# Modulation by VectorE: weight pieces multiplied by the conditions and added up there, TensorE left with the sum over partitions

## The chip, the cores and the metric

The kernel runs on one core of a Trainium2 chip. The time is device microseconds of one execution. Three executions of the kernel before took 2509.3 to 2510.86 us, median 2510.45. A profile is one more execution, with its own time.

## The reference

Two small transformer blocks run one after the other, all in float32. Block 1 (256 tokens, width 1024, two layers) has in each layer a retention and stick-breaking sub-layer and a gated feed-forward sub-layer. Block 2 (two layers) works on block 1's output and on a context of 256 more tokens, and has in each layer a feed-forward, a mixing and a second feed-forward sub-layer. What matters here is how block 2 gets its modulation: nine vectors of width 1024 per layer and stream, which shift, scale and gate the input and output of its three sub-layers.

```python
sc = jax.nn.silu(c)          # (1, 1024), the tokens' condition
scc = jax.nn.silu(c_ctx)     # (1024,), the context's condition
for l in range(DEPTH):       # w_mod[l] is 1024 x 9216
    mod_x = (sc @ w_mod[l] + b_mod[l]).reshape(b_, N_MOD, 1, D_MODEL)
    mod_h = (scc @ w_mod[l] + b_mod[l]).reshape(N_MOD, 1, D_MODEL)
...
adaln_in  = rmsnorm(s, g_pre) * (1 + scale) + shift
adaln_out = s + weight * gate * rmsnorm(y, g_post)
```

In the last layer the context only gives keys and values to the mixing sub-layer. So of its nine vectors the context needs the first five alone.

## The kernel before, in words

**Sub-layers.** The list SUBS holds ten, numbered in order of time: 0 and 2 are retention, 1 and 3 the feed-forward of block 1, 4, 5 and 6 the first layer of block 2 (feed-forward, mix, feed-forward), 7, 8 and 9 its second layer. Each has a wide part (input times weights, in chunks of 512 columns, four weight units to a chunk) and a tall part (hidden rows times weights). A feed-forward sub-layer has 11 chunks, so 44 wide and 22 tall units; retention has 7 chunks, so 28 wide units. `u_wide` and `u_tall` are the numbers of the first unit of either part.

**A weight unit** is 128 x 1024 floats, 512 KB. SP loads it into a ring of four (`load_main`), ScalarE casts it to a high part (`whi`, L1102), VectorE subtracts that from it for a low part (`wlo`, L1663, in `split_lo`), and TensorE multiplies by both (`mm`, L588). ScalarE may cast unit u only when TensorE is done with unit u-4.

**Passes.** In block 1 a chunk is two passes over its four units, LEAD with the first 128 tokens and TRAIL with the others; one unit in one pass is six matmuls. In block 2's sub-layers of four tiles the chunks after the first go "across": one pass with 24 matmuls for each unit.

**The gate rows.** In block 1's feed-forward sub-layers VectorE forms for each chunk and stream a gate row (`hrow`, L1912, in `gates`), and TensorE transposes it (L647, `gate_transposes`). VectorE's program order is: TRAIL gate row of chunk c-1, LEAD gate row of chunk c, the four splits of chunk c+1, and so on. TensorE transposes the TRAIL row of chunk c-1 after the second LEAD unit of chunk c. Across chunks have no transposes: ScalarE writes `pgate`, and VectorE multiplies two products a chunk (`hid`, L1957, in `pair_out`), the first ahead of the chunk's fourth split.

**Retention.** VectorE's work between splits (`attention1`) is tied to chunks: score rows at chunk 2, `softplus` at 3, exponents at 4, and at 6 statistics, decay products (L2018) and norms. TensorE's later scores wait for the decay products.

**Modulation.** The 2 x 9216 columns are 36 chunks of 512, in nine groups of four. For each group TensorE works through eight steps k of 128 rows each: four matmuls, one for each chunk of the group, with the two conditions (in a stationary tile `cstat` of 32 columns) against 128 x 512 of the weights (`mraw`). The four lie in four column strips of the array, in PSUM bank 2. The steps are hosted by other work: step k comes behind every other unit of sub-layers 1 (two groups), 3 (two), 4 (two), 6 (two) and 7 (one). After the eighth, VectorE copies the bank to `mrow` (L1671), TensorE turns it into columns (four matmuls with `sel`), and VectorE adds the bias into `modT` (L1679). Both VectorE steps are called from `split_lo` some units later. Before block 2's sub-layers `sub_columns` makes the scale and gate columns from `modT`, and POOL spreads the gate columns to rows (`gain_rows`).

**Memory.** `mraw` holds two steps of 1 MB in the region that the mixers use for `prob`, `ws` and `wmask`. The context is loaded into `x` tiles 2 and 3 in sub-layer 0, and wanted at the end of sub-layer 3.

Of the kernel before, what the change touches and what calls it, by code (L numbers as in the profile page):

```python
# [7 lines left out]
F32 = mybir.dt.float32  # L8
# [144 lines left out]
def mod_plan():  # L153


    after, rows_at, cols_at = {}, {}, {}
    g = 0
# [7 lines left out]
    return after, rows_at, cols_at  # L165


QUADS_AFTER, ROWS_AT, COLS_AT = mod_plan()
N_QUADS = len(QUADS_AFTER)
QUAD_UNIT = {q: u for u, q in QUADS_AFTER.items()}  # L170
assert N_QUADS == 2 * MOD_CHUNKS * DEPTH
N_Q4 = 48

# [62 lines left out]
def build(nc, a, out):  # L236
    ctx = ExitStack()
    with ctx:  # L238
# [78 lines left out]
        sel = sb("sel", [P, 8])  # L317
        cstat = sb("cstat", [P, KD, 32])
        modT = sb("modT", [P, DEPTH, N_MOD * KD, 2])
# [40 lines left out]
        raw_landed = [sem(f"raw_landed{i}") for i in range(RING)]  # L360
        mraw_landed = [sem(f"mraw_landed{i}") for i in range(2)]
        ws_landed = sem("ws_landed")
# [6 lines left out]
        unit_done = sem("unit_done")  # L369
        mod_used = sem("mod_used")  # L370
        mod_rows = sem("mod_rows")
# [58 lines left out]
        gains = nc.dram_tensor("gains", (2, D), F32).ap()  # L430
        n_consts, n_small, n_late, n_block2 = 2, 3, 4, 5

        LATE_AT = {6: ("cs1", cs1), 8: ("tri", tri), 9: ("future", future), 12: ("rmask", rmask)}
        BLOCK2_AT = {20: ("bmod", bmod), 22: ("cs2", cs2), 23: ("post", post), 24: ("bcol", bcol)}
        block = ctx.enter_context(nc.Block())


# [78 lines left out]
        def _(sp):  # L516
# [4 lines left out]

            def load_mod(q):
                if q >= 2:
                    sp.wait_ge(mod_used, q - 1)
                g, k = q // KD, q % KD
                chunks = a["w_mod"].rearrange("(c u) p n -> c u p n", u=4)[4 * g:4 * g + 4, k // 2]
                src = chunks[:, :, CH * (k % 2):CH * (k % 2) + CH].rearrange("c p n -> p c n")
                sp.dma_start(mraw[:, q % 2, :, :], src).then_inc(mraw_landed[q % 2], 16)

            def load_mods(u):  # L530
                after_mix = SUBS[6]["u_wide"] + 4
                if u == after_mix:

                    sp.wait_ge(a_split, SUBS[6]["a0"])
                    load_mod(N_Q4)
                    load_mod(N_Q4 + 1)
                for q in range(2, N_QUADS):
                    if q not in (N_Q4, N_Q4 + 1) and QUAD_UNIT[q - 2] + 2 * RING == u:
                        load_mod(q)

# [17 lines left out]
            for u in range(RING, N_UNITS):  # L558
                load_main(u, u % RING)
                if u in LATE_AT:  # L560
                    name, dst = LATE_AT[u]
                    constant(name, dst, late_landed)
                if u in BLOCK2_AT:
                    name, dst = BLOCK2_AT[u]
                    constant(name, dst, block2_landed)
                if u == 30:
                    sp.dma_start(x[:, 2:4, :], a["ctx"].rearrange("b (t p) d -> p (b t) d", p=P)).then_inc(block2_landed, 16)
                if u in (26, 27):
# [14 lines left out]
        def _(pe):  # L583
# [30 lines left out]

            def mod_step(q):
                g, k = q // KD, q % KD
                pe.wait_ge(mraw_landed[q % 2], 16 * (q // 2 + 1))
                if q == 0:
                    pe.wait_ge(c_split, 1)
                if k == 0 and g:  # L620
                    pe.wait_ge(mod_rows, g)
                for j in range(4):
                    last = mm(ps[32 * j:32 * j + 32, 2 * BANK:3 * BANK], cstat[:, k, :], mraw[:, q % 2, j, :],
                              k == 0, k == KD - 1)
                last.then_inc(mod_used, 1)

# [8 lines left out]
            def modulation(u):  # L635
                if u in QUADS_AFTER:
                    mod_step(QUADS_AFTER[u])
                if u in COLS_AT:
                    mod_columns(COLS_AT[u])
# [102 lines left out]
            def tall_pass(s, nxt, g, st):  # L742
# [20 lines left out]
                for k, which in turns:  # L763
# [29 lines left out]
                    if len(tiles) - 1 in which:  # L793
                        last.then_inc(unit_done, 1)
                    if g == 0 and st == LEAD and s["kind"] == "ffn" and not across(s) and k == (0 if len(tiles) == 2 else 1):
                        gate_transposes(s, s["chunks"] - 1, TRAIL)
# [291 lines left out]
        def _(act):  # L1088
# [131 lines left out]
            def turn(s, nxt, st):  # L1220
# [19 lines left out]
                elif s["i"] == 2 * DEPTH - 1:  # L1240
                    if st == LEAD:
                        act.wait_ge(block2_landed, 16 * n_block2)
# [409 lines left out]
        def _(dve):  # L1652
# [7 lines left out]
            def split_lo(u):  # L1660
                slot = u % RING
                dve.wait_ge(hi_done, u + 1)
                nc.vector.tensor_tensor(wlo[:, slot, :], raw[:, slot, :], whi[:, slot, :].bitcast(F32),  # L1663
                                        ALU.subtract).then_inc(w_split, 1)
                modulation(u - RING - 1)

            def mod_rows_out(g):
                dve.wait_ge(mod_used, KD * (g + 1))
                if g:
                    dve.wait_ge(mod_cols, g)  # L1670
                nc.vector.tensor_copy(mrow[:, :], bank(2)).then_inc(mod_rows, 1)  # L1671

            def mod_out(g):
# [3 lines left out]
                for j in range(4):  # L1677
                    l, c = divmod(4 * g + j, MOD_CHUNKS)
                    last = nc.vector.tensor_tensor(modT[:, l, 4 * c:4 * c + 4, :], src[:, :, 2 * j:2 * j + 2],  # L1679
# [3 lines left out]
            def modulation(u):  # L1683
                if u in ROWS_AT:
                    mod_rows_out(ROWS_AT[u])
                if u in COLS_AT:
                    mod_out(COLS_AT[u])

            def mean_square(t):
# [605 lines left out]
            def mixer2(s):  # L2295
# [53 lines left out]
                dve.wait_ge(mixT_act, n["mixT"])  # L2349

            def sub_columns(s):

                l, j = s["l"], s["j"]
                weight = 1.0 if j == 1 else 0.5
                streams = s["tt"] // 2
# [3 lines left out]
                for st in range(streams):  # L2359
                    gt = modT[:, l, (3 * j + 2) * KD:(3 * j + 3) * KD, st]  # L2360
                    last = nc.vector.scalar_tensor_tensor(gcol[:, st, :], gt, weight, post[:, c_post(l, j), :], ALU.mult, ALU.mult)
                if j == 1:
# [7 lines left out]
            dve.sem_inc(gate_done, LEAD4)  # L2370
            nc.vector.memset(cstat[:, :, :], 0.0).then_inc(dve_link, 1)
            n["link"] += 1
            nc.vector.memset(ones[:, :], 1.0)
# [9 lines left out]
            dve.wait_ge(c_silu, 1)  # L2383
            nc.vector.tensor_copy(cstat[:, :, 0:2], cT[:, :, :])
            nc.vector.tensor_copy(sel[:, :].rearrange("p (j t) -> p j t", j=4),
# [26 lines left out]
        def _(pool):  # L2412
# [16 lines left out]
            def gain_rows(s):  # L2429
# [73 lines left out]
            for i, s in enumerate(SUBS):  # L2503
# [6 lines left out]
                if s["kind"] == "mix":  # L2510
                    pool.wait_ge(mod_used, N_Q4 if s["l"] == 0 else N_QUADS)
                    pool.dma_start(ws[:, :, :], a["ws"][s["l"]]).then_inc(ws_landed, 16)
# [128 lines left out]
```

## Time and profile before

| | |
|---|---|
| median of three executions | 2510.45 us |
| the profiled execution's own time | 2511.7 us |
| its span, first to last instruction | 2509.5 us |
| mean granted TensorE clock | 0.987 |
| issues of `mraw` loads: count, size, median landing | 72, 1024 KB, 6.6 us |
| issues of weight unit loads: count, size, median landing | 524, 512 KB, 3.4 us |
| HBM read | 361.35 MB |

All times in rows are microseconds from the start of the span, unless marked ns. A matmul's record is longer than the step to the next one, since matmuls are pipelined, so starts are what to compare. The page names an instruction by its line in the kernel, and what it writes and reads by the program's names.

### The profile page before, as it was taken

What the parts mean: (1) busy time and instruction counts of PE and PEld (TensorE: products, weight loads), DVE (VectorE), ACT (ScalarE), POOL (GpSimd) and SP (SyncE); (2) the same over time, 40 slices, a digit from 0 to 9 for tenths busy, and PEclk for the clock granted to TensorE, in tenths of its full rate; (3) what the DMA queues carried; (4) which work ended last, traced back from release to release, by engine and by line L of the source; (5) the groups of instructions that cost most, each with busy time, mean ns of one, the idle gap of its engine ahead of it and who ended that gap; (6) DMA issues with size and microseconds to landing.
All of it is one profiled execution on the core that took longest, in us unless ns stands there. A gap on an engine that the chain in (4) does not pass through costs nothing. (4 is left out here: it accounts for less than half of the span.)

```text
span 2509.5 us, 29213 instructions
## 1 busy us (share of the span) xinstructions
PE 2418.1 (96%) x11296; PEld 1902.9 (76%) x11296; DVE 1144.3 (46%) x1900; ACT 1021.5 (41%) x1766; POOL 164.2 (7%) x205
## 2 busy tenths in 40 slices
PE   8999999999999999999989999999999999997998
PEld 6776777766877778877677777887778887766777
DVE  5654455644552223363656222335323335456455
ACT  6443446543542222354545222234322234445444
POOL 1200003000010000013001000000000000310000
PEclk9999999999999999999989999999999999999999
DMA  6558654478545532323103554322442222322554
GB/s 212 188 185 293 236 175 164 138 261 292 194 138 185 175 134 91 103 69 125 43 26 109 193 176 168 109 85 92 161 142 93 100 86 92 115 70 76 181 187 143
DMA packets 118728, 364.34 MB, mean 145 GB/s; under 512 B 11072, under 2 KB 11712, under 8 KB 118592
## 3 DMA queue, kind: packets, MB, share of 16 engines
q1 hardware_dynamic: 116336, 355.62, 41.2%
q0 software_dynamic: 2256, 6.86, 0.9%
q8 instruction: 91, 1.49, 0.2%
q14 instruction: 45, 0.37, 0.1%
HBM read 361.35 MB, written 1.09 MB: 144 GB/s over the span
## 5 line engine op out<-in xcount | busy, mean ns | idle before, releaser
L1663 DVE TENSOR_TENSOR wlo<-raw,whi 128x1024 fp32r<-128x1024 f32 x524 | 644.2, 1234 | 732.4 <-ACT whi L1102 728.3
L1102 ACT CAST whi<-raw 128x1024 fp32r<-128x1024 f32 x524 | 548.2, 1050 | 618.2 <-PE ps L588 607.9
L588 PE MATMUL ps<-whi,xhi 128*128 128x512 f32 x1136 | 470.3, 414 | 25.9 <-ACT fbuf L1132 14.3
L588 PE MATMUL ps<-whi,xlo 128*128 128x512 f32 x1136 | 449.9, 396 | 0.0
L588 PE MATMUL ps<-wlo,xhi 128*128 128x512 f32 x1136 | 448.8, 395 | 0.0
L588 PE MATMUL ps<-whi,ahi 128*128 128x512 f32 x952 | 374.5, 393 | 7.6 <-DVE alo L1924 5.0
L588 PE MATMUL ps<-xhi,whi 128*128 128x512 f32 x960 | 378.9, 395 | 0.0
L588 PE MATMUL ps<-xhi,wlo 128*128 128x512 f32 x960 | 373.8, 389 | 0.0
L588 PE MATMUL ps<-xlo,whi 128*128 128x512 f32 x960 | 373.6, 389 | 0.0
L588 PE MATMUL ps<-whi,alo 128*128 128x512 f32 x952 | 371.8, 391 | 0.0
L588 PE MATMUL ps<-wlo,ahi 128*128 128x512 f32 x952 | 371.6, 390 | 0.0
L588 PEld LDWEIGHTS ps<-whi,xhi 128*128 128x128 f32 x1136 | 217.6, 192 | 99.3 <-issue 46.5
L588 PEld LDWEIGHTS ps<-whi,xlo 128*128 128x128 f32 x1136 | 216.7, 191 | 48.7
L588 PEld LDWEIGHTS ps<-wlo,xhi 128*128 128x128 f32 x1136 | 218.1, 192 | 39.3
L588 PEld LDWEIGHTS ps<-xhi,whi 128*128 128x128 f32 x960 | 180.2, 188 | 67.6 <-issue 31.9
L588 PEld LDWEIGHTS ps<-whi,ahi 128*128 128x128 f32 x952 | 179.4, 188 | 47.0 <-ACT proj L1330 4.8
L588 PEld LDWEIGHTS ps<-xhi,wlo 128*128 128x128 f32 x960 | 180.2, 188 | 38.3
L588 PEld LDWEIGHTS ps<-whi,alo 128*128 128x128 f32 x952 | 179.4, 188 | 37.9
L588 PEld LDWEIGHTS ps<-xlo,whi 128*128 128x128 f32 x960 | 180.3, 188 | 36.0
L588 PEld LDWEIGHTS ps<-wlo,ahi 128*128 128x128 f32 x952 | 179.7, 189 | 36.4
L1116 ACT CAST ahi<-hid 128x128 fp32r<-128x128 f32 (+1 forms) x264 | 86.4, 350 | 203.7 <-PE ps L588 203.6
L2423 POOL TENSOR_TENSOR rstd<-ms,mhalf 128x1 f32<-128x1 f32 (+1 forms) x55 | 38.7, 704 | 1946.4 <-DVE ms L1824 1319.5
(163 smaller groups left out, 1660.8 us busy)
## 6 DMA issues: line engine op xcount, KB each, us to landing
raw<-in_w SPq DMA_DIRECT2D x524, 512.0 KB, 3.4
mraw<-in_w_mod SPq DMA_DIRECT2D x72, 1024.0 KB, 6.6
grow<-gains POOLq DMA_DIRECT2D x11, 512.0 KB, 5.8
x<-in_x SPq DMA_DIRECT2D x2, 512.0 KB, 5.2
x<-in_ctx SPq DMA_DIRECT2D x1, 1024.0 KB, 7.7
out<-x SPq DMA_DIRECT2D x2, 512.0 KB, 2.6
rmask<-in_rmask SPq DMA_DIRECT2D x1, 768.0 KB, 5.2
ws<-in_ws POOLq DMA_DIRECT2D x2, 256.0 KB, 7.4
```

What stands on the lines that cost most here:

```text
L588: return nc.tensor.matmul(o, lhsT, rhs, start=start, stop=stop, skip_group_check=True)
L1102: nc.scalar.copy(whi[:, slot, :], raw[:, slot, :]).then_inc(hi_done, 1)
L1116: nc.scalar.copy(ahi[:, w * aslot:w * aslot + w], src[:, row, P * tiles[0]:P * tiles[0] + w]).then_inc(a_hi_done, 1)
L1663: nc.vector.tensor_tensor(wlo[:, slot, :], raw[:, slot, :], whi[:, slot, :].bitcast(F32), ALU.subtract).then_inc(w_split, 1)
L2423: nc.gpsimd.tensor_tensor(rstd[:, m0:m], ms[:, m0:m], mhalf[:, m0:m], ALU.pow).then_inc(rstd_ready, 1)
```

## The change

The two conditions no longer go through TensorE with the weights. The columns of `cT` are used by VectorE as scalars for each partition: a piece of the weights (128 x 2 chunks x 512, 512 KB; 16 to a group) is multiplied by one condition's scalars and added to an accumulator (`macc`), then by the other's. TensorE only sums the accumulators over the 128 partitions, with a stationary tile that has a single column of ones for each condition (`unit_col`), once for each group. Groups 7 and 8, which the context does not need, are done for the tokens alone.

The hosts differ as well: sub-layer 1 has group 0, sub-layer 2 group 8, sub-layer 3 group 1, and sub-layers 4, 6 and 7 have two each (2 and 3, 4 and 5, 6 and 7). In 1 and 3 a piece follows the split of every third unit from offset 4 on, so up to offset 49, which is in the tall part. In 2, 4, 6 and 7 a piece follows every unit of the host's stretches. `macc` lies in `rows`, which block 1's feed-forward sub-layers do not use meanwhile; the accumulator of group 8 lies in `x` tiles 2 and 3, so the context is loaded later (`CTX_AT` is unit 16 of sub-layer 3). Group 4 holds the gate of sub-layer 6, and is now ready only within that sub-layer: its gate columns are formed there, and POOL waits for them.

```diff
 def mod_plan():
-    for i, groups in ((1, 2), (3, 2), (4, 2), (6, 2), (7, 1)):
-        for j in range(groups):
-            first = SUBS[i]["u_wide"] + 4 + 16 * j
-            for k in range(KD):
-                after[first + 2 * k] = KD * g + k
-            rows_at[first + 14], cols_at[first + 18] = g, g
-            g += 1
+    def host(g, i, first, step, ctx=True):
+        u0 = SUBS[i]["u_wide"]
+        if i == 2:
+            pieces.extend(u0 + u for u in (*range(8, 16), *range(20, 28)))
+            summed = SUBS[3]["u_wide"] + 1
+        else:
+            pieces.extend(u0 + first + step * p for p in range(2 * KD))
+            summed = pieces[-1] - (2 if step == 1 else 1)
+        sum_at[summed] = cols_at[summed + 4] = len(groups)
+        groups.append((g, ctx))
+
+    host(0, 1, 4, 3)
+    host(8, 2, 8, 1, ctx=False)
+    host(1, 3, 4, 3)
+    for i, g in ((4, 2), (6, 4), (7, 6)):
+        host(g, i, 4, 1)
+        host(g + 1, i, 20, 1, ctx=g + 1 < 7)
...
-        mraw = at("mraw", [P, 2, 4, CH], F32, r_m)
+        mraw = at("mraw", [P, 4, 2, CH], F32, r_m)
+        macc = at("macc", [P, 2, 4, CH], F32, places["rows"])
+        macc_r = at("macc_r", [P, 1, 4, CH], F32, places["x"] + 8192)
...
             def load_mod(p):
+                if p >= 4:
+                    sp.wait_ge(mod_added, p - 3)
...
             def load_mods(u):
-                after_mix = SUBS[6]["u_wide"] + 4
-                if u == after_mix:
+                if u == SUBS[6]["u_wide"] + 2:
                     sp.wait_ge(a_split, SUBS[6]["a0"])
-                    load_mod(N_Q4)
-                    load_mod(N_Q4 + 1)
...
+                    for p in range(N_P4, N_P4 + 4):
+                        load_mod(p)
+                for p in range(4, N_PIECES):
+                    if p not in range(N_P4, N_P4 + 4) and PIECE_UNIT[p - 4] + RING + 1 == u:
+                        load_mod(p)
...
-                if u == 30:
-                    sp.dma_start(x[:, 2:4, :], a["ctx"].rearrange("b (t p) d -> p (b t) d", p=P)).then_inc(block2_landed, 16)
+                if u == CTX_AT:
+                    sp.wait_ge(mod_summed, 2)
+                    sp.dma_start(x[:, 2:4, :], a["ctx"].rearrange("b (t p) d -> p (b t) d", p=P)).then_inc(ctx_landed, 16)
...
-            def mod_step(q):
+            def mod_sum(q):
+                parts = 2 if GROUPS[q][1] else 1
+                pe.wait_ge(mod_added, 2 * KD * (q + 1))
...
+                for i in range(parts):
+                    for j in range(4):
+                        last = mm(ps[32 * j:32 * j + 32, 2 * BANK:3 * BANK], unit_col[:, i, :], accumulator(q)[:, i, j, :],
+                                  i == 0, i == parts - 1)
+                last.then_inc(mod_summed, 1)
...
             def split_lo(u):
...
                 modulation(u - RING - 1)
+                if u in PIECE_AFTER:
+                    mod_piece(PIECE_AFTER[u])
+
+            def mod_piece(p):
+                q, k, half = p // (2 * KD), p % (2 * KD) // 2, p % 2
+                dve.wait_ge(mraw_landed[p % 4], 16 * (p // 4 + 1))
+                piece = mraw[:, p % 4, :, :]
+                if k:
+                    dve.wait_ge(mod_added, p - 1)
+                elif q:
+                    dve.wait_ge(mod_summed, q)
+                for i in range(2 if GROUPS[q][1] else 1):
+                    acc = accumulator(q)[:, i, 2 * half:2 * half + 2, :]
+                    if k:
+                        last = nc.vector.scalar_tensor_tensor(acc, piece, cT[:, k, i:i + 1], acc, ALU.mult, ALU.add)
+                    else:
+                        last = nc.vector.tensor_scalar(acc, piece, cT[:, k, i:i + 1], None, ALU.mult)
+                last.then_inc(mod_added, 1)
...
             def modulation(u):
...
                 if u in COLS_AT:
                     mod_out(COLS_AT[u])
+                    if COLS_AT[u] == LATE_GATE:
+                        dve.wait_ge(mod_taken, LATE_GATE + 1)
+                        gate_columns(SUBS[6]).then_inc(gate_ready, 1)
...
             def gain_rows(s):
                 pool.wait_ge(cols_ready, n["cols"])
+                if s["i"] == 6:
+                    pool.wait_ge(gate_ready, 1)
```

## Rows read from the trace of the kernel before

**Rows 1.** The page's busy time of each engine, with its share of the span.
```profile
PE 2418.1 (96%) x11296; PEld 1902.9 (76%) x11296; DVE 1144.3 (46%) x1900; ACT 1021.5 (41%) x1766; POOL 164.2 (7%) x205
```
**Rows 2.** Timeline, VectorE then TensorE, at a chunk's end: start, us, idle before.
```profile
277.43 0.68 DVE L1671 COPY mrow<-ps 128x512 f32<-128x512 f32 x1
278.03 0.47 DVE L1912 SCALAR_TENSOR_TENSOR hrow<-ps,rstd,sgate 128x256 f32<-128x256 f32 x1
...
278.56 0.44 PE L647 MATMUL ps<-ident,hrow 128*128 128x128 f32 x2 [0.65 <-DVE hrow L1912]
```
**Rows 3.** Groups of instructions: busy us, mean ns of one, idle before them.
```profile
L588 PE MATMUL ps<-mraw,cstat 128*32 128x512 f32 x576 | 76.7, 605 | 0.0
...
L1832 DVE SCALAR_TENSOR_TENSOR x<-rows,rstd,x 128x1024 f32<-128x1024 f32 x20 | 25.6, 1281 | 5.2 <-POOL rstd L2423 5.0 <-issue 0.2
...
L1704 DVE TENSOR_SCALAR rows<-x,rstd 128x1024 f32<-128x1024 f32 x22 | 16.5, 752 | 10.1 <-POOL rstd L2423 10.1
```
**Rows 4.** Timeline of VectorE in sub-layer 4: first gate product of four chunks.
```profile
912.70 0.69 DVE L1957 TENSOR_TENSOR hid<-pgate,ps 128x512 f32<-128x512 f32 x1 [3.64 <-ACT pgate L1297]
...
936.91 0.69 DVE L1957 TENSOR_TENSOR hid<-pgate,ps 128x512 f32<-128x512 f32 x1 [3.63 <-ACT pgate L1297]
...
959.57 0.69 DVE L1957 TENSOR_TENSOR hid<-pgate,ps 128x512 f32<-128x512 f32 x1 [3.31 <-ACT pgate L1297]
...
981.33 0.69 DVE L1957 TENSOR_TENSOR hid<-pgate,ps 128x512 f32<-128x512 f32 x1 [2.40 <-ACT pgate L1297]
```
**Rows 5.** Timeline of TensorE: a modulation step in sub-layer 1 and the next matmul.
```profile
167.53 1.06 PE L588 MATMUL ps<-mraw,cstat 128*32 128x512 f32 x8
168.53 0.50 PE L588 MATMUL ps<-whi,xhi 128*128 128x512 f32 x1
```
**Rows 6.** Timeline of VectorE in sub-layer 3's first chunk, without modulation work.
```profile
505.19 2.59 DVE L1663 TENSOR_TENSOR wlo<-raw,whi 128x1024 fp32r<-128x1024 f32 x2 [1.39 <-ACT whi L1102]
508.16 1.22 DVE L1663 TENSOR_TENSOR wlo<-raw,whi 128x1024 fp32r<-128x1024 f32 x1 [0.37 <-ACT whi L1102]
509.55 1.23 DVE L1663 TENSOR_TENSOR wlo<-raw,whi 128x1024 fp32r<-128x1024 f32 x1 [0.16 <-ACT whi L1102]
510.69 0.48 DVE L1912 SCALAR_TENSOR_TENSOR hrow<-ps,rstd,sgate 128x256 f32<-128x256 f32 x1
```
**Rows 7.** Timeline of VectorE, then TensorE, in sub-layer 2 (chunks 3 and 6).
```profile
403.51 4.63 DVE L1663 TENSOR_TENSOR wlo<-raw,whi 128x1024 fp32r<-128x1024 f32 x4 [2.10 <-ACT whi L1102]
...
445.03 4.63 DVE L1663 TENSOR_TENSOR wlo<-raw,whi 128x1024 fp32r<-128x1024 f32 x4 [9.17 <-ACT whi L1102]
...
452.21 0.55 DVE L2018 TENSOR_TENSOR wts<-ps,rmask 128x384 f32<-128x384 f32 x1
...
406.29 0.39 PE L588 MATMUL ps<-whi,xhi 128*128 128x512 f32 x1
...
455.61 0.82 PE L588 MATMUL ps<-qkT 128*128 128x256 f32 x4
```
**Rows 8.** Timeline of VectorE where sub-layer 4's across chunks begin.
```profile
756.53 2.36 DVE L1663 TENSOR_TENSOR wlo<-raw,whi 128x1024 fp32r<-128x1024 f32 x2 [10.98 <-ACT whi L1102]
...
766.55 0.69 DVE L1957 TENSOR_TENSOR hid<-pgate,ps 128x512 f32<-128x512 f32 x1 [3.63 <-ACT pgate L1297]
```
**Rows 9.** Timeline of TensorE: long waits, first and last of ten, then of seven.
```profile
70.31 0.50 PE L588 MATMUL ps<-es,tri 128*128 128x256 f32 x1 [2.03 <-DVE zs L2027]
...
2300.45 0.33 PE L611 MATMUL ps<-ident,rows 128*128 128x128 f32 x1 [2.58 <-DVE rows L1704]
...
723.84 0.48 PE L611 MATMUL ps<-ident,rows 128*128 128x128 f32 x1 [3.34 <-DVE rows L1704]
...
2314.84 0.47 PE L611 MATMUL ps<-ident,rows 128*128 128x128 f32 x1 [5.86 <-DVE rows L1704]
```
**Rows 10.** Two stretches after such waits: busy us by engine; PEclk is the granted clock.
```profile
70.60:74.00 3.40, 3.40 (x11) 2.83 (x10) 0.59 (x2) 1.11 (x3) 3.06 (x4) 0.50 0.77 275
2300.50:2303.90 3.40, 2.43 (x14) 1.82 (x14) 2.50 (x6) 2.33 (x7) 0.00 (x0) 1.00 0.40 140
```

More of the change, by code:

```diff
@@ L153, in mod_plan @@
 def mod_plan():
-    after, rows_at, cols_at = {}, {}, {}
-    g = 0
-    for i, groups in ((1, 2), (3, 2), (4, 2), (6, 2), (7, 1)):
-        for j in range(groups):
-            first = SUBS[i]["u_wide"] + 4 + 16 * j
-            for k in range(KD):
-                after[first + 2 * k] = KD * g + k
-            rows_at[first + 14], cols_at[first + 18] = g, g
-            g += 1
[L165 to L172, printed above, removed]
+    groups, pieces, sum_at, cols_at = [], [], {}, {}
+    def host(g, i, first, step, ctx=True):
[14 more added lines that the diff above has]
+        host(g + 1, i, 20, 1, ctx=g + 1 < 7)
+    return groups, pieces, sum_at, cols_at
+GROUPS, PIECE_UNIT, SUM_AT, COLS_AT = mod_plan()
+PIECE_AFTER = {u: p for p, u in enumerate(PIECE_UNIT)}
+N_PIECES = len(PIECE_UNIT)
+assert sorted(g for g, _ in GROUPS) == list(range(2 * MOD_CHUNKS * DEPTH // KD)) and len(PIECE_AFTER) == N_PIECES
+N_P4 = 80
+LATE_GATE = [g for g, _ in GROUPS].index(4)
 def weight_units():
@@ L317, in build @@
         sel = sb("sel", [P, 8])
-        cstat = sb("cstat", [P, KD, 32])
+        unit_col = sb("unit_col", [P, 2, 32])
         modT = sb("modT", [P, DEPTH, N_MOD * KD, 2])
@@ L360, in build @@
         raw_landed = [sem(f"raw_landed{i}") for i in range(RING)]
-        mraw_landed = [sem(f"mraw_landed{i}") for i in range(2)]
+        mraw_landed = [sem(f"mraw_landed{i}") for i in range(4)]
         ws_landed = sem("ws_landed")
@@ L369, in build @@
         unit_done = sem("unit_done")
-        mod_used = sem("mod_used")
+        mod_added = sem("mod_added")
+        mod_summed = sem("mod_summed")
+        gate_ready = sem("gate_ready")
+        ctx_landed = sem("ctx_landed")
         mod_rows = sem("mod_rows")
@@ L520, in load_main, with load_mod @@
                 sp.dma_start(raw[:, slot, :], a["w"][WEIGHTS[u]]).then_inc(raw_landed[slot], 16)
[L522 to L526, printed above, removed]
+            def load_mod(p):
+                if p >= 4:
+                    sp.wait_ge(mod_added, p - 3)
+                k, half = p % (2 * KD) // 2, p % 2
+                c0 = 4 * GROUPS[p // (2 * KD)][0] + 2 * half
+                chunks = a["w_mod"].rearrange("(c u) p n -> c u p n", u=4)[c0:c0 + 2, k // 2]
                 src = chunks[:, :, CH * (k % 2):CH * (k % 2) + CH].rearrange("c p n -> p c n")
-                sp.dma_start(mraw[:, q % 2, :, :], src).then_inc(mraw_landed[q % 2], 16)
+                sp.dma_start(mraw[:, p % 4, :, :], src).then_inc(mraw_landed[p % 4], 16)
             def load_mods(u):
-                after_mix = SUBS[6]["u_wide"] + 4
-                if u == after_mix:
+                if u == SUBS[6]["u_wide"] + 2:
                     sp.wait_ge(a_split, SUBS[6]["a0"])
-                    load_mod(N_Q4)
-                    load_mod(N_Q4 + 1)
-                for q in range(2, N_QUADS):
-                    if q not in (N_Q4, N_Q4 + 1) and QUAD_UNIT[q - 2] + 2 * RING == u:
-                        load_mod(q)
+                    for p in range(N_P4, N_P4 + 4):
[3 more added lines that the diff above has]
+                        load_mod(p)
             def constant(name, dst, sem_, broadcast=False):
@@ L613, in transposes_in @@
                             ins.then_inc(tr_ready, 1)
-            def mod_step(q):
-                g, k = q // KD, q % KD
-                pe.wait_ge(mraw_landed[q % 2], 16 * (q // 2 + 1))
+            def mod_sum(q):
+                parts = 2 if GROUPS[q][1] else 1
+                pe.wait_ge(mod_added, 2 * KD * (q + 1))
                 if q == 0:
                     pe.wait_ge(c_split, 1)
[L620 to L625, printed above, removed]
+                else:
+                    pe.wait_ge(mod_rows, q)
+                for i in range(parts):
[3 more added lines that the diff above has]
+                last.then_inc(mod_summed, 1)
             def mod_columns(g):
@@ L794, in tall_pass @@
                         last.then_inc(unit_done, 1)
+                    if st == TRAIL and s["tt"] == 2:
+                        modulation(unit)
                     if g == 0 and st == LEAD and s["kind"] == "ffn" and not across(s) and k == (0 if len(tiles) == 2 else 1):
@@ L2349, in mixer2, with gate_columns @@
                 dve.wait_ge(mixT_act, n["mixT"])
+            def gate_columns(s):
+                l, j = s["l"], s["j"]
+                weight = 1.0 if j == 1 else 0.5
+                for st in range(s["tt"] // 2):
+                    gt = modT[:, l, (3 * j + 2) * KD:(3 * j + 3) * KD, st]
+                    last = nc.vector.scalar_tensor_tensor(gcol[:, st, :], gt, weight, post[:, c_post(l, j), :], ALU.mult, ALU.mult)
+                return last
             def sub_columns(s):
                 l, j = s["l"], s["j"]
-                weight = 1.0 if j == 1 else 0.5
-                streams = s["tt"] // 2
                 for st in range(s["tw"] // 2):
@@ L2358, in sub_columns @@
                     last = nc.vector.scalar_tensor_tensor(acol[:, st, :], sc, 1.0, cols[:, c_pre(l, j), :], ALU.add, ALU.mult)
-                for st in range(streams):
-                    gt = modT[:, l, (3 * j + 2) * KD:(3 * j + 3) * KD, st]
-                    last = nc.vector.scalar_tensor_tensor(gcol[:, st, :], gt, weight, post[:, c_post(l, j), :], ALU.mult, ALU.mult)
+                if s["i"] != 6:
+                    last = gate_columns(s)
                 if j == 1:
@@ L2370, in _ @@
             dve.sem_inc(gate_done, LEAD4)
-            nc.vector.memset(cstat[:, :, :], 0.0).then_inc(dve_link, 1)
-            n["link"] += 1
+            link(nc.vector.memset(unit_col[:, :, :], 0.0))
+            for i in range(2):
+                nc.vector.memset(unit_col[:, i, i:i + 1], 1.0)
             nc.vector.memset(ones[:, :], 1.0)
```

25 lines of the change are left out of this document (14 added, 11 removed).

## The prediction, made before the change had run

> **What bounds the kernel now.** I read the page first: TensorE is busy for 96% of the span, VectorE for less than half [rows 1]. A share is only an average, so the next question was which wait ends last in each stage that the change touches, read from the timelines of TensorE and VectorE. Nearly everywhere TensorE waits for nothing, so work taken from it is time won. But in the feed-forward sub-layers of block 1 (1 and 3) VectorE is only just in time: after the four splits of the next chunk's weight units comes the TRAIL gate row (L1912), and the transposes of that row (L647) stand in TensorE's queue after the second LEAD unit. In one chunk a copy of a modulation row (L1671, next start 0.60 us later) lies between last split and gate row, and the transposes then wait 0.65 us [rows 2]. So what VectorE gets ahead of that gate row goes on to TensorE almost one to one. This is the row on which the forecast turns.
>
> **What leaves TensorE.** 576 records of `cstat` by `mraw` are 72 steps of eight [rows 3]. What one costs in elapsed time is best read in the across chunks of sub-layer 4: from gate product to gate product 24.21 us with two steps (912.70 to 936.91), 21.76 without (959.57 to 981.33) [rows 4], so 1.22 us each, and 72 x 1.22 = 87.8. In the steps that come back, seven groups need two sets of four matmuls and two need one. A set after another costs 1.0 (start to next start, 167.53 to 168.53) [rows 5]: 9 x 1.22 + 7 x 1.0 = 18.0. **Net -69.8.** The column matmuls are the same nine times four.
>
> **Rows and columns.** In block 1 four groups had their copy (0.60) and the additions behind it (I estimate half of that) ahead of a gate row, about 3.6. Afterwards only the one summed in sub-layer 3's first chunks does (0.9); the two summed in the tall part meet splits with time to spare. **-2.7.**
>
> **What VectorE gets.** Seven groups of 16 pieces with two instructions, two groups with one: 256, of which the first k's 32 are plain products (nearest row 752 ns) and 224 multiply and add (1281 ns, the same form on x) [rows 3], 311 us in all. Four splits in a row take 4.63 us, which is 1.13 from start to start for 1.23 of duration [rows 7], so a neighbour hides about 0.09 and a piece of two costs 2.4, a first one 1.34. The Trainium skill says otherwise (VectorE: DVE Perf Modes, "The DRAIN you can't avoid"): the next instruction does not start before the pipe is empty. By it a piece would cost its full two durations, and the forecast would be some 4 us later, as an estimate. The trace does not agree, since these rows show an overlap, so the sum goes by the rows.
>
> *Sub-layers 1 and 3.* A chunk without modulation shows where VectorE waits between its splits: starts at 505.19, 506.55 (two in 2.59, the second 1.23 long), 508.16, 509.55, gate row at 510.69 [rows 6]. Against 1.13 that leaves 0.23, 0.48 and 0.26 of idle time, and none after the last. A piece behind the first split can use 0.97, behind the second 0.74, the third 0.26, the fourth nothing, so it delays the gate row by 1.4, 1.7, 2.1 or 2.4; pieces behind first and fourth together by 3.8. The offsets 4, 7, 10, ... 43 put them so: chunk 1 first and fourth (first k: 2.7 - 1.0 = 1.7); chunks 2, 5, 8 third (6.4); 3, 6, 9 second (5.0); 4, 7, 10 first and fourth (11.5). Offset 46 falls in the tall group whose gate row is still ahead (2.4), offset 49 delays only splits (0 to 2.4; I take 0.8, since weights there have about one pass to spare). 27.8 per sub-layer, **+55.6** for both. Bounds: 0 if TensorE did not follow, 30 x 2.4 = 72 if nothing is absorbed. [Rows 2] is the nearest and says it follows.
>
> *Sub-layer 2* (retention, one instruction per piece, 1.2). Chunk 2 starts early enough. In chunk 3 the splits begin at 403.51 and TensorE reads the second unit from 406.29 [rows 7]: the second split would end at 403.51 + 1.13 + 1.2 + 1.23 = 407.1, 0.8 late, and each of the next two loses 0.97 against a pass of 1.36, in all 2.7. Chunk 5 just fits. In chunk 6 the splits begin at 445.03; four pieces put everything behind them 4.8 later, so the decay product at 452.21 (0.55) ends near 457.6, while TensorE needs it for the scores at 455.61 [rows 7]: 2.0, and 0.2 at splits. **+4.9**, between 0 and 16 x 1.2 = 19.
>
> *Sub-layers 4, 6, 7* (96 pieces). With no modulation step the gate product still has 2.40 idle before it [rows 4], and the other gaps are longer; a piece of 2.4 fits, and TensorE needs that product only one pass into the next chunk. Only the entry is tight: two splits run together from 756.53 and the first product comes at 766.55 [rows 8], 764.2 without two steps. Three pieces put it near 766.2; 2.0 late, of which TensorE has 1.0 to 1.4. **+3.0** for three stages, between 0 and 6. The wait of a group's first piece for the sum before it blocks VectorE's queue for up to 5 us, with splits behind it that TensorE wants two units later; nothing.
>
> *Loads.* 144 of 512 KB for 72 of 1024 KB, the same bytes. On SP each stands behind the weight load of the unit five further on, whose own wait is for a split that comes after the piece freeing the buffer, so it holds up nothing; it has three units until it is used. The context's load moves to sub-layer 3 and is wanted at its end. The four loads at the start of sub-layer 6 wait for the mixer's last share with one weight load less issued before them; that weight is used after the turn. All at nothing; were one late, VectorE's in-order queue would hold the next splits too, 1 us for 1 us. POOL's wait for the late gate is done half a sub-layer before the rows are read.
>
> **The clock.** Ten waits of TensorE lasted 2.0 to 2.6 us (first 70.31, last 2300.45, without the kernel's start) and seven 3.2 to 5.9 (723.84 to 2314.84) [rows 9]. After the first the granted clock stood at 0.50 for 3.40 us, after the last of the ten at 1.00 [rows 10]; so it fell after six of the ten and six of the seven. Such a stretch costs at most half of 3.40; I take 1.4. The change makes waits of about 2.2 (third split, three times), 2.5 (offset 46) and 3.6 (first and fourth, three times) in each of two sub-layers, and one of 2.0 in sub-layer 2: 9 x 0.6 + 6 x 0.87 = 10.6 falls, **+14.8**, between 0 and 27. The Trainium skill (TensorE: Matmul & The Clock Gate, "HAM oscillation") describes a loop with a wait in each turn that begins every turn at the lower clock. By it the time would be that of rival (b) below; the trace agrees in part, since five of the seventeen waits were not followed by a fall.
>
> **The sum**, against the profiled execution's 2511.7: -69.8 - 2.7 + 55.6 + 4.9 + 3.0 + 14.8 = +5.8, so 2517.5, or 2516.2 against the median, which is 1.25 lower. I call it 2516.
>
> **Rivals.** (a) *The clock holds:* waits in the middle of dense work are not followed by falls. 2516 - 14.8 = 2501, faster. The place is the 15 long waits; with six or seven falls the change comes out even, with fewer than three it is a gain that can be told. For it: four of the ten waits; against: the other six, and twelve of seventeen in all. (b) *Every gate wait brings the lower clock,* those under 2 us too: 22 gate waits and the one in sub-layer 2 are 23 x 1.4 = 32.2 instead of 14.8, 2533. Against: one in three long waits was not followed by a fall. (c) *VectorE's queue is hidden*, the change pays all that it takes from TensorE: 2516 - 78 = 2438. Only the averages speak for it; [rows 2] speaks against. (d) *About even:* half of the clock's price, and sub-layer 2 absorbs its pieces: 2516 - 7.4 = 2509, and with the second 2504. (e) *Lateness in sub-layer 2 and loads:* pieces not absorbed (19 instead of 4.9), 2530.
>
> **Chances.** Forecast (2508 to 2525) 0.45, (a) 0.19, (b) 0.07, (c) 0.03, (d) 0.16, (e) 0.10. About 0.2%, 5 us, is what a measurement can tell here from no change. Faster: (a), (c) and a little of (d), 0.23. Slower: (b), (e) and three quarters of the forecast, 0.51. The rest, 0.26, lies within. The forecast's own range is 2508 to 2525; for 8 in 10 it reaches into (a) and (e): 2500 to 2532.
>
> **What would show it.** Right: L647's wait for L1912 grows from a few us to about 50 in sub-layers 1 and 3, which get some 16 us longer each (9 without the clock) while 4, 6 and 7 get shorter (about 14, 14 and 4); gate products keep their pace of 21.76; the mean granted clock falls from 0.987 toward 0.98; VectorE's busy time grows by about 311. Wrong: L647 waits no longer than now (then c); no new stretches of low clock (a); TensorE waits for splits in sub-layers 4, 6 and 7, or VectorE for `mraw` loads, which I priced at nothing.

## The result, and the profile after

The changed kernel takes 2515.3 us (median of 18 runs, 2509.9 to 2519.7) against 2510.7 for the kernel before (18 runs): 1.0018 times, with an interval of 1.001 to 1.0025. It is slower by about as much as can be told from no change. The forecast was 2516. The profiled execution took 2519.5, which is 4.2 above the median, with a span of 2517.7 (before: 2509.5). So stages read from the two profiles add up to 8.2 us more, where the medians differ by 4.6.

First the page's busy times, then the longest waits of TensorE by what ended them (us in total, times, longest):

```profile
PE 2364.7 (94%) x10848; PEld 1907.1 (76%) x10848; DVE 1428.7 (57%) x2157; ACT 1023.0 (41%) x1766; POOL 165.0 (7%) x205
```

```profile
PE ps L677 <- DVE hrow L1966: 55.9, 22, 5.4
...
PE ps L616 <- DVE wlo L1695: 10.3, 14, 2.3
...
PE ps L616 <- DVE wts L2072: 1.9, 1, 1.9
```

TensorE is busy 53 us less than before [rows 1], and still the span is longer: what it no longer does, it now waits. VectorE's busy time grows by 284 us; the 311 of the prediction counted durations in full, and neighbours overlap by about 0.09 each. The mean granted clock is 0.983 (before: 0.987). The transposes of the gate row (L677, before L647) wait 22 times for VectorE, 55.9 us in all; in the kernel before the same wait was 4.0 us in 8 times. Next the span by sub-layer, a stretch from the first wide matmul of one to that of the next. Each line has the busy time of TensorE, of its weight loads, of VectorE, ScalarE and GpSimd, with the number of instructions, and at the end the granted clock, the share of the DMA engines and GB/s. Sub-layers 1, 2, 3, 4, 6 and 7, the kernel before:

```profile
144.10:362.10 218.00, 213.06 (x996) 157.55 (x997) 107.71 (x155) 98.57 (x164) 1.09 (x2) 0.99 0.68 236
362.10:493.80 131.70, 123.32 (x600) 101.84 (x601) 79.05 (x138) 74.11 (x116) 24.78 (x20) 0.99 0.43 144
493.80:711.90 218.10, 212.37 (x1004) 157.06 (x1005) 110.36 (x165) 100.18 (x168) 3.34 (x5) 1.00 0.69 241
711.90:1107.10 395.20, 388.48 (x1768) 306.70 (x1769) 140.21 (x204) 118.28 (x189) 8.98 (x14) 0.99 0.38 128
...
1355.90:1746.90 391.00, 386.25 (x1768) 304.18 (x1768) 139.42 (x197) 117.32 (x188) 9.00 (x13) 1.00 0.40 139
1746.90:2127.30 380.40, 376.45 (x1696) 303.97 (x1696) 138.80 (x197) 116.19 (x187) 9.05 (x13) 1.00 0.33 111
```

The same six of the changed kernel:

```profile
142.90:373.80 230.90, 200.68 (x876) 158.61 (x877) 141.02 (x182) 98.70 (x164) 1.09 (x2) 0.97 0.55 187
373.80:514.90 141.10, 127.85 (x601) 104.04 (x601) 97.71 (x154) 74.66 (x116) 25.66 (x20) 0.96 0.56 194
514.90:754.10 239.20, 204.89 (x901) 161.74 (x901) 144.86 (x197) 100.60 (x168) 3.35 (x5) 0.96 0.56 189
754.10:1134.30 380.20, 372.55 (x1672) 304.81 (x1672) 211.80 (x268) 118.33 (x189) 9.17 (x14) 1.00 0.39 133
...
1383.70:1760.20 376.50, 371.24 (x1673) 303.54 (x1673) 211.27 (x263) 117.50 (x188) 8.69 (x13) 1.00 0.41 140
1760.20:2135.80 375.60, 371.37 (x1665) 304.58 (x1665) 193.44 (x250) 116.22 (x187) 9.06 (x13) 1.00 0.40 135
```

In block 2 sub-layers 4, 6 and 7 are shorter by 15.0, 14.5 and 4.8, while VectorE does some 70 us more in each of the first two. Block 1 takes it back: sub-layers 1, 2 and 3 are longer by 12.9, 9.4 and 21.1, and their granted clock is lower. How it is lost shows in one chunk of sub-layer 1, VectorE's timeline and then TensorE's first instruction behind the wait:

```profile
286.45 2.48 DVE L1713 SCALAR_TENSOR_TENSOR macc<-mraw,cT,macc 128x1024 f32<-128x1024 f32 x2
288.85 3.49 DVE L1695 TENSOR_TENSOR wlo<-raw,whi 128x1024 fp32r<-128x1024 f32 x3
292.25 2.47 DVE L1713 SCALAR_TENSOR_TENSOR macc<-mraw,cT,macc 128x1024 f32<-128x1024 f32 x2
294.64 0.47 DVE L1966 SCALAR_TENSOR_TENSOR hrow<-ps,rstd,sgate 128x256 f32<-128x256 f32 x1
...
295.17 0.44 PE L677 MATMUL ps<-ident,hrow 128*128 128x128 f32 x2 [3.40 <-DVE hrow L1966]
```

One piece stands behind the first split and one behind the fourth. The three splits between follow without a gap, the gate row comes when all of it is done, and TensorE has then been idle for 3.40 us. Right behind that gate row VectorE itself is idle for 3.8 us, until the next LEAD gate. The first three of these waits, with pieces behind first and fourth split (first k), third, and second split:

```profile
162.06 0.44 PE L677 MATMUL ps<-ident,hrow 128*128 128x128 f32 x2 [1.80 <-DVE hrow L1966]
...
175.90 0.44 PE L677 MATMUL ps<-ident,hrow 128*128 128x128 f32 x2 [2.22 <-DVE hrow L1966]
...
190.87 0.44 PE L677 MATMUL ps<-ident,hrow 128*128 128x128 f32 x2 [1.75 <-DVE hrow L1966]
```

### The profile page after: what moved, and what is told of

It reads as the page before. It is cut to its first block and busy times, and to the rows that moved or that the text cites. A ratio compares the mean times of both kernels' runs of the same rounds, so it can differ in the third digit from the quotient of the medians.

```text
span 2517.7 us, 28788 instructions
## 1 busy us (share of the span) xinstructions
PE 2364.7 (94%) x10848; PEld 1907.1 (76%) x10848; DVE 1428.7 (57%) x2157; ACT 1023.0 (41%) x1766; POOL 165.0 (7%) x205
## 5 line engine op out<-in xcount | busy, mean ns | idle before, releaser
L1713 DVE SCALAR_TENSOR_TENSOR macc<-mraw,cT,macc 128x1024 f32<-128x1024 f32 x210 | 260.3, 1278 | 0.0
L1978 DVE TENSOR_TENSOR alo<-hid,ahi 128x128 fp32r<-128x128 f32 (+1 forms) x264 | 88.4, 354 | 161.9 <-ACT ahi L1148 161.5
```

Source lines behind the costliest of these rows:

```text
L1713: last = nc.vector.scalar_tensor_tensor(acc, piece, cT[:, k, i:i + 1], acc, ALU.mult, ALU.add)
L1978: nc.vector.tensor_tensor(alo[:, w * aslot:w * aslot + w], src[:, row, P * tiles[0]:P * tiles[0] + w], ahi[:, w * aslot:w * aslot + w].bit ...
```

## The experiments

**1. Place or amount.** The first experiment keeps all the work and moves it by a few instructions: in sub-layers 1 and 3 VectorE does the pieces behind the TRAIL gate row, in its idle time.

```diff
+            if step == 3:
+                pieces.extend(u0 + 4 * c + 3 for c in (1, 1, 2, 3, 3, 4, 5, 5, 6, 7, 7, 8, 9, 9, 10, 11))
...
                     if c and ffn:
                         gates(s, c - 1, TRAIL)
+                        if s["blk"] == 1:
+                            mod_pieces(s["u_wide"] + 4 * c + 3)
```

> The same 16 pieces in each of sub-layers 1 and 3, but VectorE does them right behind a chunk's TRAIL gate row, where it now idles 3.8 us, instead of between the splits ahead of it. Theory (the place ahead of the gate row costs, not the work): TensorE's wait for the gate row goes from 55.9 us back under 10, the stretches of lower clock behind those waits go too (about 10 us), so some 2455 us (2448 to 2465), well under the kernel before. Rival (the amount: VectorE's 311 us of new work, or its loads, lengthen these sub-layers wherever they stand): 2500 to 2520.

It took 2446.9 us (4 runs; 0.9743 of the kernel before, 0.973 to 0.9755), a little below the 2448 to 2465 of the theory. VectorE's timeline in a chunk of sub-layer 1, the wait for the gate row, and the stretches of sub-layers 1 and 3:

```profile
170.24 1.22 DVE L1702 TENSOR_TENSOR wlo<-raw,whi 128x1024 fp32r<-128x1024 f32 x1 [0.16 <-ACT whi L1141]
171.39 0.48 DVE L1977 SCALAR_TENSOR_TENSOR hrow<-ps,rstd,sgate 128x256 f32<-128x256 f32 x1
171.78 1.27 DVE L1724 SCALAR_TENSOR_TENSOR macc<-mraw,cT,macc 128x1024 f32<-128x1024 f32 x1
```

```profile
PE ps L684 <- DVE hrow L1977: 2.3, 2, 1.8
```

```profile
142.80:339.30 196.50, 193.07 (x876) 154.43 (x877) 142.55 (x182) 98.66 (x164) 1.09 (x2) 1.00 0.64 220
...
480.60:682.80 202.20, 195.90 (x900) 156.25 (x900) 146.06 (x197) 100.35 (x168) 3.60 (x5) 1.00 0.64 223
```

VectorE is as busy as in the changed kernel (142.6 and 146.1 against 141.0 and 144.9), the two sub-layers are 34.4 and 37.0 us shorter, and the clock is back at 1.00. What was lost there was lost to the place ahead of the gate row.

**2. The instructions left out.** The counterpart leaves the work out and keeps the places. Only the pieces of the first k, four in all, are still done ahead of a gate row.

```diff
+                if q in (0, 2) and k:
+                    dve.sem_inc(mod_added, 1)
+                    return
```

> In sub-layers 1 and 3 only the first k's plain products are done; the 56 multiply-and-adds pieces of these two groups are left out (so groups 0 and 1 of the modulation are not summed over k), all loads, waits and sums stay. Theory: the same gain as from moving them behind the gate row, 2515 - 50 - 10 = 2455 us, within 6 us of that kernel. Rival (amount): over 20 us faster than the kernel with the moved pieces. Rival (the loads or the sums cost the time): no faster than 2505.

2450.1 us (4 runs, 0.9756, 0.9742 to 0.9769). What is left out are 28 pieces of two instructions, 56 in all. Without them the kernel is no faster than with them behind the gate row (2446.9), so in the right place they cost nothing that can be measured. It is even 3.2 slower: the first k's pieces still stand ahead of a gate row, and TensorE waits for it three times, 6.1 us in all, against twice and 2.3 us there. The rival of amount falls, and so does that of the loads and the sums.

**3. The clock alone.** The gate rows stay as late as they are; only TensorE is kept from being idle.

```diff
+            FILL = {1: (7, 9, 7, 14, 9, 7, 14, 9, 7, 14, 10), 3: (7, 22, 7, 14, 9, 7, 14, 9, 7, 14, 10)}
+
+            def fill(s, c):
+                slot = (s["u_wide"] + 4 * c + 5) % RING
+                for _ in range(FILL[s["i"]][c]):
+                    mm(bank(7), operand(s)[0][:, 0, 0:P], whi[:, slot, 0:CH], True, True)
+
             def gate_transposes(s, c, st):
...
+                if s["i"] in FILL and st == TRAIL:
+                    fill(s, c)
```

> TensorE does 7 to 22 extra 128x512 matmuls into an unused bank ahead of each TRAIL gate transpose in sub-layers 1 and 3, about as long as it waits there now (7 for a wait of 1.75 us, 9 for 2.2, 14 for 3.4). VectorE's part is unchanged, so the gate row comes no earlier; only TensorE is not idle. Theory (about a quarter of the cost is the lower clock after the waits, 9 falls at 1 to 1.4 us): 2503 to 2507 us and a higher mean granted clock. Rival (the clock costs nothing in time, since TensorE waits for VectorE again anyway): 2513 to 2518. Rival (extra matmuls add their own time): over 2518.

2500.3 us (6 runs, 0.996, 0.9948 to 0.9972): 15.0 less than the changed kernel, with 227 more matmuls. The wait for the gate row, and the stretches of sub-layers 1 and 3:

```profile
PE ps L686 <- DVE hrow L1975: 4.1, 21, 0.2
```

```profile
139.70:364.40 224.70, 218.61 (x984) 174.25 (x984) 141.11 (x182) 98.72 (x164) 1.09 (x2) 1.00 0.57 192
...
505.40:736.20 230.80, 224.12 (x1021) 178.63 (x1021) 144.96 (x197) 100.61 (x168) 3.34 (x5) 1.00 0.58 196
```

The granted clock is 1.00 in both, and they are 6.2 and 8.4 us shorter, 14.6 together. TensorE still waits about 0.2 us for 21 of the 22 gate rows, so there the extra matmuls end before the row comes and add no time. The 14.6 is what the lower clock costs there, more than the 9 to 12.6 that I had expected, so the time lies below the theory's 2503 to 2507.

**4. Sub-layer 2, moved within it.** Of its 16 pieces three of the four in chunk 3 and one of chunk 6 are moved, two to chunk 4 and two behind chunk 6.

```diff
-            pieces.extend(u0 + u for u in (*range(8, 16), *range(20, 28)))
+            pieces.extend(u0 + u for u in (8, 9, 10, 11, 15, 17, 18, 20, 21, 22, 23, 24, 25, 26, 28, 29))
```

> Only sub-layer 2's pieces are placed otherwise: three of the four in chunk 3 (where GpSimd's rotary products run at the same time and VectorE's instructions take 1.7 to 2.4 us instead of 1.23 to 1.28) and one of the four in chunk 6 go to splits of chunks 4 and 7 that have idle time around them. Theory: the waits of 2.30 and 2.23 us for splits of chunk 3 and most of the 1.92 before the scores go, with the lower clock behind them some 8 us: about 2507. Rival (the pieces only move the lateness to another chunk): 2513 to 2517. Rival (GpSimd slows the splits there with or without pieces, so half remains): 2511.

2514.4 us (12 runs, 1.0008, 0.9999 to 1.0017): the first rival. The waits for chunk 3's splits are gone, but a new one has come in chunk 4 (VectorE's timeline there, then TensorE's first instruction behind it):

```profile
428.70 2.32 DVE L1713 SCALAR_TENSOR_TENSOR macc_r<-mraw,cT,macc_r 128x1024 f32<-128x1024 f32 x1
430.94 2.28 DVE L1695 TENSOR_TENSOR wlo<-raw,whi 128x1024 fp32r<-128x1024 f32 x1
433.14 1.74 DVE L1713 SCALAR_TENSOR_TENSOR macc_r<-mraw,cT,macc_r 128x1024 f32<-128x1024 f32 x1
434.80 1.74 DVE L1695 TENSOR_TENSOR wlo<-raw,whi 128x1024 fp32r<-128x1024 f32 x1
...
437.15 0.76 PE L616 MATMUL ps<-es,tri 128*128 128x256 f32 x1 [6.66 <-DVE zs L2081]
```

The long instructions moved with the pieces: 2.32 and 1.74 us for a piece that takes 1.28 elsewhere, 2.28 and 1.74 for a split of 1.23. GpSimd's rotary products, which begin at the end of chunk 3's splits (416.86), run on through chunk 4 without a pause, where they paused for 6.93 us in the changed kernel. I had counted on idle time there that these durations ate up.

**5. Sub-layer 2 and sub-layer 7.** The group is taken out of sub-layer 2 altogether, on top of the first experiment. A step of 2 means two pieces behind each split.

```diff
-    host(8, 2, 8, 1, ctx=False)
...
+    host(6, 7, 4, 1)
+    host(7, 7, 20, 2, ctx=False)
+    host(8, 7, 28, 2, ctx=False)
```

> The pieces of sub-layers 1 and 3 behind the gate row as in the first experiment, and the group of sub-layer 2 is hosted by sub-layer 7 instead: its two groups with one instruction per piece stand there two pieces behind each split of units 20 to 27 and 28 to 35. Theory (sub-layer 2 is 9.35 us longer only because of its pieces, and the across chunks have room for 2.4 us behind each split): sub-layer 2 back to 132, sub-layer 7 about 1 us longer for the sum, in all 2446.9 - 9.3 + 0.5 = 2438 us (2435 to 2441). Rival (the loads, now two per unit there, or the queue behind each split come late in sub-layer 7): 2444 or more. Rival (sub-layer 2 is longer for another reason): 2447.

2444.7 us (5 runs, 0.9734, 0.9721 to 0.9748), the fastest here, but its interval overlaps that of the first experiment, and the theory's 2435 to 2441 is missed. By stages sub-layer 2 is back at 133.2 (141.3 in the first experiment), so the pieces were what lengthened it. Sub-layer 7 gets 2.1 longer, with 16 more records of TensorE (the sum and the columns) and no new wait over 0.5. Sub-layer 3 gets 2.7 longer in spite of 15 records less: the gate wait of its second chunk is 3.49 us instead of 1.81, for weights that land late (experiment 7), and 6.8 us at the lower clock begin there, where the first experiment has none in this sub-layer. The rival that names sub-layer 7 has the time, but the place is another.

**6. Without the rotary products.**

```diff
-                        rope(v4, cos, (t14, t24), swap)
+                        if s["i"] != 2:
+                            rope(v4, cos, (t14, t24), swap)
```

> The changed kernel with GpSimd's rotary products of sub-layer 2 left out (queries and keys of that sub-layer are not rotated); everything else as it was. Theory (GpSimd's products and VectorE's instructions on the same SBUF slow each other in chunks 3 and 4): the pieces there take 1.28 us instead of up to 2.3 and the splits 1.23 instead of 1.7 to 2.3; the two waits of 2.30 and 2.23 us for chunk 3's splits come down to the 2.7 us in all that the prediction had; sub-layer 2 takes 137 to 139 us instead of 141.05. Rival (the long instructions have another cause, such as the place of the accumulator): the durations and waits stay, sub-layer 2 stays at 141.

2508.6 us (10 runs, 0.9996, 0.9987 to 1.0005), and sub-layer 2 takes 136.1, a little less than the 137 to 139 of the theory. Chunk 3 of sub-layer 2 in VectorE's timeline of the changed kernel, and GpSimd's at the same time in a second piece:

```profile
414.76 1.28 DVE L1713 SCALAR_TENSOR_TENSOR macc_r<-mraw,cT,macc_r 128x1024 f32<-128x1024 f32 x1
415.96 1.22 DVE L1695 TENSOR_TENSOR wlo<-raw,whi 128x1024 fp32r<-128x1024 f32 x1
417.09 2.37 DVE L1713 SCALAR_TENSOR_TENSOR macc_r<-mraw,cT,macc_r 128x1024 f32<-128x1024 f32 x1
419.38 1.74 DVE L1695 TENSOR_TENSOR wlo<-raw,whi 128x1024 fp32r<-128x1024 f32 x1
...
422.73 2.28 DVE L1695 TENSOR_TENSOR wlo<-raw,whi 128x1024 fp32r<-128x1024 f32 x1
```

```profile
417.09 1.29 POOL L2514 TENSOR_TENSOR rope<-proj,cs 128x512 f32<-128x512 f32 x1 [36.29 <-ACT proj L1362]
418.46 3.26 POOL L2516 TENSOR_TENSOR rope<-proj,cs 128x256 f32<-128x256 f32 x2
```

And the same chunk without the rotary products:

```profile
413.19 1.28 DVE L1713 SCALAR_TENSOR_TENSOR macc_r<-mraw,cT,macc_r 128x1024 f32<-128x1024 f32 x1
414.39 1.22 DVE L1695 TENSOR_TENSOR wlo<-raw,whi 128x1024 fp32r<-128x1024 f32 x1
415.52 1.28 DVE L1713 SCALAR_TENSOR_TENSOR macc_r<-mraw,cT,macc_r 128x1024 f32<-128x1024 f32 x1
416.72 1.22 DVE L1695 TENSOR_TENSOR wlo<-raw,whi 128x1024 fp32r<-128x1024 f32 x1
```

In the changed kernel the durations jump at 417.09, the moment GpSimd begins; without its products they stay at 1.28 and 1.22. The three waits of TensorE for splits of this chunk go from 0.68, 2.30 and 2.23 us to 0.67, 0.67 and 0.68. The accumulator's place is the same in both, so it alone is not the cause.

**7. The late chunk of sub-layer 3.** Its wait of 5.45 us was the longest of the 22 for a gate row, and no place of a piece gives more than 3.40. TensorE's first instruction behind it, then ScalarE's timeline, which shows that a weight unit was late, and the DMA issues of that stretch (KB, median us to landing), which were late as a whole while GpSimd's gain store of 4 KB was under way:

```profile
553.03 0.47 PE L677 MATMUL ps<-ident,hrow 128*128 128x128 f32 x1 [5.45 <-DVE hrow L1966]
```

```profile
546.46 1.05 ACT L1134 CAST whi<-raw 128x1024 fp32r<-128x1024 f32 x1 [3.96 <-DMA raw<-in_w]
```

```profile
raw<-in_w SPq DMA_DIRECT2D x7, 512.0 KB, 10.3
...
gains<-gcol POOLq DMA_DIRECT2D x1, 4.0 KB, 11.1
```

```diff
+                if s["i"] == 3:
+                    pool.wait_ge(w_split, s["u_wide"] + 26)
                 for st in range(streams):
                     pool.dma_start(gains[st].rearrange("(k p) -> p k", p=P), gcol[:, st, :],
...
```

> The kernel with the pieces behind the gate row and sub-layer 2's group in sub-layer 7, in which GpSimd holds the gain store of sub-layer 3 (4 KB, 10.9 us to land) and the 512 KB load behind it back until 26 of that sub-layer's units are split. Theory (weight loads issued while that store runs land only after it, which is why chunk 2's gate row is late there and not in sub-layer 1, which has no such store): the wait before chunk 1's TRAIL transposes in sub-layer 3 (5.45 us in the changed kernel, 3.49 and 1.81 in the two kernels without pieces ahead of the gate row) is under 0.5, and one of 1 to 4 us appears around chunk 6 or 7; the time is within 4 us of 2444.7. Rival (the loads are late because the sub-layer begins with a burst of them): the wait in chunk 2 stays at 1.8 to 3.5 us, and none appears later.

2447.9 us (4 runs, 0.974, 0.9723 to 0.9756). The DMA issues around chunks 1 and 2 of sub-layer 3 with the store held back, and TensorE's timeline while it now runs:

```profile
raw<-in_w SPq DMA_DIRECT2D x9, 512.0 KB, 4.4
```

```profile
563.64 0.80 PE L624 MATMUL ps<-whi,xhi 128*128 128x512 f32 x1 [3.53 <-DVE wlo L1703]
...
567.47 0.48 PE L685 MATMUL ps<-ident,hrow 128*128 128x128 f32 x1 [0.90 <-DVE hrow L1978]
```

The loads land in 4.4 us instead of 8.4 in experiment 5, the second chunk's wait is gone, and waits of 3.53 and 0.90 us appear where the store (547.09 to about 562) now stands. So the wait follows the store. GpSimd's 512 KB load was moved with it, but it is issued only when the store has landed (535.66 against 535.36 in the changed kernel), and by then a weight load issued 3.2 us behind the store had been under way for 8 us; so the store delays loads by itself. Moving it gains no time: sub-layer 3 takes 208.2 us against 205.0 in experiment 5, with 13.6 us at the lower clock against 6.8. In the kernel before the same loads were late too (ScalarE waited 2.01 and 0.85 for them), and no wait of TensorE came of it.

## Why the prediction was right

The mechanism and the sum held; two terms were made up of other parts than I had put in. That the time came within 1 us of 2516 is in part luck, since misses cancel. Against what was forecast for them, sub-layers 1, 2 and 3 came out 3.1 us shorter, 3.7 longer and 5.1 longer, and the three of block 2 together 2.3 shorter.

- *What leaves TensorE* (-69.8). The three block 2 stages with their entries come out at -34.3 for about -32 forecast. TensorE has no wait over 0.5 at the three entries (0.48, 0.48 and 0.49, 1.5 us in all), half of the 3.0. Experiment 1, without the gate waits, bears the term out as a whole, within 4 us: it is 63.8 below the kernel before, or 73.4 without the 9.6 by which sub-layer 2 is longer, where -69.8, -2.7 and +3.0 make -69.5.
- *Gate rows* (+55.6, with -2.7 for rows and columns 52.9). The wait grew by 51.9, and the splits behind offset 49 brought 0.69 in each sub-layer (0.8). By place: first k in chunk 1 1.80 (forecast 1.7), third split 2.22 (2.1), second 1.75 (1.7), first and fourth 3.40 (3.8), offset 46 2.42 and 2.45 (2.4). A piece of two goes from start to start in 2.40, as worked out from [rows 7]. Reading the gaps between VectorE's splits in [rows 6] was thus good for a few tenths. What I did not see is the 5.45 in sub-layer 3: there the forecast was 2.1, and the weight loads held up behind the gain store gave the rest. "Loads: all at nothing" failed at this one point, by 3.3 us. That is part of why sub-layer 3 lost 21.1 and sub-layer 1 12.9 where I said 16 for each. A fall of the clock more than in sub-layer 1, one in sub-layer 1 of the kernel before (149.09) that is gone, and the sum of group 8, which sub-layer 3 does, are the other parts that the traces show. On the overlap of neighbours, the section of the Trainium skill that I set against the rows (VectorE: DVE Perf Modes, "The DRAIN you can't avoid") says in the same paragraph that a next operation that is not held starts earlier; so it leaves room for what the rows show, and I had read it too narrowly.
- *Sub-layer 2* (+4.9). Its waits went from 8.4 to 13.3 us, so the sum is met, but not by the steps named. The stretch itself is 9.4 longer: it has three falls of the clock where the kernel before has one, about 3.2 us more, against 0.8 in the forecast (0.6 falls at 1.4). Chunk 3 cost 5.2 instead of 2.7, since GpSimd stretched VectorE's instructions (experiment 6 gives 2.0 without); chunk 6 cost 1.92 (2.0); and a wait in chunk 4 that was there before (2.24) shrank to 0.24, as TensorE was late already. The Trainium skill has the rule that I did not weigh (SBUF — State Buffer, "Who interferes with whom"): a VectorE instruction with two SBUF inputs contends with a GpSimd instruction that reads SBUF, and the one that comes second is blocked. The trace agrees: 2.28 and 2.37 us instead of 1.23 and 1.28, and only with the rotary products running; the piece of 2.37 us, which begins together with a product of 1.29, ends 1.08 behind it. The sign stood in the trace of the kernel before, where the products ran from 406.99 to 429.65 and the next chunk's four splits took 7.33 us instead of the 4.63 of [rows 7]:

```profile
415.35 7.33 DVE L1663 TENSOR_TENSOR wlo<-raw,whi 128x1024 fp32r<-128x1024 f32 x4
```

- *The clock* (+14.8). Experiment 3 measures 14.6 in sub-layers 1 and 3. Of the waits there nine were followed by a stretch of 3.4 us at the lower of the clock's two levels (a granted clock of 0.50, 1.2 GHz). Three stretches of 3.40 us show it, the first behind a wait of 3.39 us, the others behind one of 2.22 and one of 3.40 (us, TensorE busy with instructions, granted clock, DMA share, GB/s):

```profile
206.50:209.90 3.40, 3.40 (x16) 1.00 0.67 273
221.30:224.70 3.40, 3.40 (x10) 0.55 0.73 280
583.80:587.20 3.40, 3.40 (x11) 0.55 0.55 225
```

  The eight waits under 1.85 us brought none, five of the seven of 2.2 to 2.5 us did, three of the six near 3.4 us, and the one of 5.45. So rival (b), a fall at each, is out, and so is (a). Nor did (d) come about, which took half of the clock's price, or (e), with 14 us more in sub-layer 2. Over sub-layers 1 to 3 the changed kernel has ten such stretches more than the kernel before, with 10.6 forecast; the price is 14.6 / 9 = 1.6 each, not 1.4, so about 16 for the ten. The count was met, but not by length, as I had sorted the waits: in sub-layer 1 all four of 2.2 to 2.5 us were followed by a fall and none of the three near 3.4, in sub-layer 3 one of the three shorter and all three longer ones. Which of several equal waits is followed by a fall is not settled by these runs. The loop that the prediction cites from the Trainium skill beside (b) (TensorE: Matmul & The Clock Gate, "HAM oscillation") waits longer in each turn than most of these 22, so it did not speak for a fall at each.
- *Rival (c)*, VectorE hidden, comes near once the pieces of sub-layers 1 and 3 stand behind the gate row: 2446.9 in experiment 1, where 2438 had been worked out for it and sub-layer 2 is still 9.6 longer than before. In sub-layers 4, 6 and 7 VectorE is hidden in the changed kernel too.

## What to carry to other kernels

When work is moved to an engine that is idle half the time, ask where in its program order the idle time lies and who waits for the instruction behind the new one: here the same instructions cost 55 us and the clock ahead of a gate row, and nothing behind it. Read the gaps of one period on that engine's timeline before placing anything, and check what GpSimd and small stores do in the same stretch. A margin on an off-path engine is also what hid late transfers before, so expect these to surface when it is spent.

## What the runs showed of the hardware that was not expected

- GpSimd's elementwise products and VectorE's instructions with SBUF operands slow each other: pieces from 1.28 to 2.37 us, splits from 1.22 to 2.28, GpSimd's own first product of a group from 1.29 to 2.05.
- The 4 KB store of sub-layer 3, from a column in SBUF to a row in memory, took 10.2 to 15.6 us in the nine profiles. The 512 KB weight loads issued while it was under way took 8.8 to 15.4 us, against a median of 3.4 over the changed kernel, and each landed after the store.
- Keeping TensorE busy with matmuls that nobody reads made the kernel 15.0 us faster than waiting idle, with the gate rows as late as in the changed kernel.
